# Stacked high and low parts for the local attention scores, and SGU values in two passes

### Which function is being tuned?

```python
q, k, v, z_a, u_b, v_b, z_b, g_logits = jnp.split(h @ w_in[l], SPLIT_IDX, axis=-1)
# local attention: 8 query heads, 2 key heads of 64, blocks of 128 queries, band of 256 keys, sinks
scores = jnp.einsum('bnqkgd,bnjkd->bnkgqj', qb, kb) * (1.0 / math.sqrt(HEAD_DIM))
probs = softmax(where(valid, scores, NEG) with the sink as one more logit)
out = jnp.einsum('bnkgqj,bnjkd->bnqkgd', probs, vb)
...
# chunked spatial gating (SGU): v_b is 1024 tokens x 512
vn = _layernorm(gelu(v_b), ln_g, ln_b).reshape(b, s // 128, 128, 4, 128)
sv = jnp.einsum('gts,bnsgc->bntgc', tril(w_s), vn) + b_s
y_b = gelu(u_b) * sv * silu(z_b)
```

### What was edited?

The scores of one head take two matmuls over 128 rows in place of three over 64. The rows of the stationary operand QX hold Q's high part on the 64 rows of key head r and its low part on the other 64. SKA holds K's high part on both halves, SKB holds K's low part on the rows of r and zeros elsewhere. The SGU values are projected in two passes, tiles 2 and 3 and then 0 and 1 of the slots, 256 columns a matmul, each pass in two units of four token blocks; the first unit of the first pass is issued in the last attention unit, ahead of the product that waits for the cut of the transposed probabilities. `tile_begun` is counted by these matmuls, and two tiny matmuls that only counted it are gone.

```diff
+    SKA = sb("SKA", [P, 2, 2, 2 * P], 207, F32R)
+    SKB = sb("SKB", [P, 2, 2, 2 * P], 211, F32R)
...
+    QX = sb("QX", [P, 2, 2, 4, P], 176, F32R)
...
                     for j in (2 * bank, 2 * bank + 1):
-                        _, l = three(psA[:, bank, (j % 2) * 256:(j % 2 + 1) * 256], QSH[rows_, i // 2, j, :], QSL[rows_, i // 2, j, :],
-                                     KSH[rows_, i // 2, :], KSL[rows_, i // 2, :], False, j % 2 == 1)
+                        out, q = psA[:, bank, (j % 2) * 256:(j % 2 + 1) * 256], QX[:, i // 2, r, j, :]
+                        nc.tensor.matmul(out, q, SKA[:, i // 2, r, :], start=False, stop=False)
+                        l = nc.tensor.matmul(out, q, SKB[:, i // 2, r, :], start=False, stop=j % 2 == 1)
...
                 if not (last and i == 3):
                     gemm(pe, u + (T_G + 1), u + (U_G + 1), (T_G + i + 1) % 4, (i + 1) % 2, halves=(0,))
+                else:
+                    pe_tokens(pe, T_VB, U_VB, [2, 3], 1, (0,))
                 pe.wait_ge(pt_ready, u + 1)
...
-        pe.wait_ge(prob_ready, 16)
-        nc.tensor.matmul(psA[:, 0, 0:1], mat("ident"), COLS[:, 0:1], start=True, stop=True).then_inc(tile_begun, 1)
-        pe_tokens(pe, T_VB, U_VB, [2, 3, 0, 1], 0, 4)
-        nc.tensor.matmul(psA[:, 0, 0:1], mat("ident"), COLS[:, 0:1], start=True, stop=True).then_inc(tile_begun, 3)
+        pe_tokens(pe, T_VB, U_VB, [2, 3], 0, (1,))
+        pe_tokens(pe, T_VB + 2, U_VB + 2, [0, 1], 2, (0, 1))
         for j in range(4):
-            gemm(pe, T_ZA + j, U_ZA + j, (T_ZA + j) % 4, j % 2, begun=1)
+            gemm(pe, T_ZA + j, U_ZA + j, (T_ZA + j) % 4, j % 2, begun=2 if j == 0 else 1)
...
     def act_swa(act):
         def cut(n, b):
-            nc.scalar.activation(QSH[:, b, :, :], Q[:, :, bass.ds(n * P, P)], ACT.Copy)
+            for r in range(2):
+                hs = slice(64 * r, 64 * r + 64)
+                nc.scalar.activation(QX[hs, b, r, :, :], Q[hs, :, bass.ds(n * P, P)], ACT.Copy)
             nc.scalar.activation(VSH[:, b, :, :], V[:, bass.ds(n, 2), :], ACT.Copy)
-            nc.scalar.activation(KSH[:, b, :], K[:, bass.ds(n * P, 2 * P)], ACT.Copy).then_inc(qs_high, 1)
+            for r in range(2):
+                hs = slice(64 * r, 64 * r + 64)
+                for half in range(2):
+                    l = nc.scalar.activation(SKA[64 * half:64 * half + 64, b, r, :], K[hs, bass.ds(n * P, 2 * P)], ACT.Copy)
+            l.then_inc(qs_high, 1)
...
     def act_sgu(act):
-            nc.scalar.activation(GV[:, 2 * v:2 * v + 2, :].rearrange("p a f -> p (a f)"), unit((U_VB + v) % 2), ACT.Gelu).then_inc(psum_free, 1)
+            nb, cs = slice(4 * (v % 2), 4 * (v % 2) + 4), slice(v // 2 * 2 * P, (v // 2 + 1) * 2 * P)
+            nc.scalar.activation(GV[:, nb, cs], unit((U_VB + v) % 2).rearrange("p (n f) -> p n f", n=4), ACT.Gelu).then_inc(psum_free, 1)
...
     def dve_swa(dve): cut(n, b)
             dve.wait_ge(qs_high, n + 1)
-            nc.vector.tensor_tensor(QSL[:, b, :, :], Q[:, :, bass.ds(n * P, P)], QSH[:, b, :, :].bitcast(F32), ALU.subtract)
+            for r in range(2):
+                hs, to = slice(64 * r, 64 * r + 64), slice(64 * (1 - r), 64 * (1 - r) + 64)
+                nc.vector.tensor_tensor(QX[to, b, r, :, :], Q[hs, :, bass.ds(n * P, P)], QX[hs, b, r, :, :].bitcast(F32), ALU.subtract)
             nc.vector.tensor_tensor(VSL[:, b, :, :], V[:, bass.ds(n, 2), :], VSH[:, b, :, :].bitcast(F32), ALU.subtract)
-            nc.vector.tensor_tensor(KSL[:, b, :], K[:, bass.ds(n * P, 2 * P)], KSH[:, b, :].bitcast(F32),
-                                    ALU.subtract).then_inc(qs_ready, 1)
+            for r in range(2):
+                hs = slice(64 * r, 64 * r + 64)
+                l = nc.vector.tensor_tensor(SKB[hs, b, r, :], K[hs, bass.ds(n * P, 2 * P)], SKA[hs, b, r, :].bitcast(F32), ALU.subtract)
+            l.then_inc(qs_ready, 1)
...
     def dve_sgu(dve):
-        for v in range(4):
+        for v in (2, 3):
             dve.wait_ge(psum_free, U_VB + v + 1)
-            for n in (2 * v, 2 * v + 1):
+            for n in range(4 * (v - 2), 4 * (v - 2) + 4):
                 link(nc.vector.bn_stats(BN6[:, n, :], GV[:, n, :]))
...
-    tiles = chunks(paired(q)) + [k, v] + chunks(g) + [vb[i] for i in (2, 3, 0, 1)]
+    tiles = chunks(paired(q)) + [k, v] + chunks(g) + vb
```

More of the change, by code:

```diff
@@ L116, in build @@
     K = sb("K", [P, P + S], 160)
-    KSH = sb("KSH", [P, 2, 2 * P], 164.5, F32R)
-    KSL = sb("KSL", [P, 2, 2 * P], 166.5, F32R)
+    SKA = sb("SKA", [P, 2, 2, 2 * P], 207, F32R)
+    SKB = sb("SKB", [P, 2, 2, 2 * P], 211, F32R)
     V = sb("V", [P, 1 + NB, P], 169)
@@ L121, in build @@
     M2 = sb("M2", [P, S], 180)
-    QSH = sb("QSH", [P, 2, 4, P], 176, F32R)
-    QSL = sb("QSL", [P, 2, 4, P], 180, F32R)
+    QX = sb("QX", [P, 2, 2, 4, P], 176, F32R)
     VSH = sb("VSH", [P, 2, 2, P], 184, F32R)
@@ L469, in body @@
                 u, n, r = it * 4 + i, it * 2 + i // 2, i % 2
-                rows_ = slice(64 * r, 64 * r + 64)
                 if r == 0:
@@ L506, in pe_swa, with pe_tokens @@
         body(3, False, True)
-    def pe_tokens(pe, t, u, tiles, begun, n_units, b0=None):
+    def pe_tokens(pe, t, u, tiles, begun, units, b0=None):
         width = len(tiles) * P
@@ L516, in pe_tokens @@
         pe.wait_ge(w_split, t + len(tiles))
-        for v in range(n_units):
+        for v in units:
             b = (b0 + v) % 2
@@ L922, in body @@
                                         PTH[:, :, :].rearrange("p a f -> p (a f)").bitcast(F32), ALU.subtract).then_inc(pt_ready, 1)
+        for r in range(2):
+            nc.vector.memset(SKB[64 * (1 - r):64 * (1 - r) + 64, :, r, :].bitcast(F32), 0.0)
         dve.wait_ge(kv_ready, 2)
@@ L1171, in pe_gla_head @@
             pe_gla_turn(pe, h - 1, 3)
-        pe_tokens(pe, t + 2, u["v0"], [(t + 2) % 4, (t + 3) % 4], 1, 2)
+        pe_tokens(pe, t + 2, u["v0"], [(t + 2) % 4, (t + 3) % 4], 1, (0, 1))
         pe.wait_ge(psum_free, u["k"] + 1)
```

### What did one profiled run look like?

One profiled execution on the slowest core, in us unless ns is written; L12 is line 12 of the kernel. 1 busy time (PEld: TensorE's weight loads), 2 busy tenths in 40 slices (PEclk: granted clock), 3 DMA queues, 4 the chain that ended last, 5 costly groups with the idle time before them and its releaser, 6 DMA issues.

```text
span 2421.0 us, 29634 instructions
## 1 busy us (share of the span) xinstructions
PE 2235.2 (92%) x11452; PEld 1872.8 (77%) x11452; DVE 1124.6 (46%) x1614; ACT 814.5 (34%) x1244; POOL 564.5 (23%) x292
## 2 busy tenths in 40 slices
PE   4899998999998799999899979999999999988996
PEld 4778877788887698898778868778778778766885
DVE  6953322533332633333334453565654655554444
ACT  3035543112022323323322124444454454443211
POOL 1322121333432131231233312111111111112320
PEclk9999999999999699999999989999999999998998
DMA  8111112112331211111131121011001001003101
GB/s 326 59 54 56 67 70 70 44 44 76 142 139 35 88 36 35 36 36 35 35 139 44 36 95 57 33 35 43 35 26 43 35 26 43 35 18 131 44 18 70
DMA packets 33459, 150.38 MB, mean 62 GB/s; under 512 B 3777, under 2 KB 3777, under 8 KB 31330
## 3 DMA queue, kind: packets, MB, share of 16 engines
q1 hardware_dynamic: 23840, 93.52, 11.2%
q10 hardware_dynamic: 9538, 55.68, 6.1%
HBM read 128.15 MB, written 21.04 MB: 62 GB/s over the span
## 4 chain that ended last, share of the span: by engine, by line
PE 80%; DVE 12%; issue 4%; ACT 3%; DMA 0%; DVEq 0%; POOL 0%; SPq 0%; ACTq 0%; POOLq 0%
PE psG L310 21%; PE psG L312 20%; PE psG L311 20%; PE psA L310 3%; PE psA L1737 3%; PE psA L312 2%; PE psA L311 2%; DVE FTL L2016 1%; PE psA L1721 1%; PE psA L1720 1%; PE psA L1644 1%; DVE FP L2001 1%; DVE M L860 1%; DVE AL L813 1%; PE psA L398 1%
## 5 line engine op out<-in xcount | busy, mean ns | idle before, releaser
L310 PE MATMUL psG<-AH,WH 128*128 128x512 f32 x2112 | 853.6, 404 | 63.8 <-DVE AL L813 31.2
L312 PE MATMUL psG<-AH,WL 128*128 128x512 f32 x2112 | 833.9, 395 | 0.0
L311 PE MATMUL psG<-AL,WH 128*128 128x512 f32 x2112 | 833.4, 395 | 0.0
L297 POOL TENSOR_SCALAR WH<-RAW 128x1024 fp32r<-128x1024 f32 x144 | 170.6, 1185 | 1770.0 <-PE psG L310 1294.5
L310 PEld LDWEIGHTS psG<-AH,WH 128*128 128x128 f32 x2112 | 402.9, 191 | 153.8 <-issue 27.4
L312 PEld LDWEIGHTS psG<-AH,WL 128*128 128x128 f32 x2112 | 402.4, 191 | 88.1
L311 PEld LDWEIGHTS psG<-AL,WH 128*128 128x128 f32 x2112 | 403.6, 191 | 73.5
L299 POOL TENSOR_TENSOR WL<-RAW,WH 128x1024 fp32r<-128x1024 f32 x144 | 394.0, 2736 | 12.0
L1887 ACT ACTIVATE FTH<-psA 128x512 fp32r<-128x512 f32 (+1 forms) x160 | 88.6, 554 | 201.2 <-PE psA L1737 200.5
L2016 DVE TENSOR_TENSOR FTL<-psA,FTH 128x512 fp32r<-128x512 f32 (+1 forms) x160 | 101.9, 637 | 104.3 <-ACT FTH L1887 101.6
L2001 DVE CUSTOM_DVE_ANT_0 FP<-psA,CB 128x256 f32<-128x256 f32 (+7 forms) x128 | 96.9, 757 | 70.6 <-PE psA L1723 70.2
(11 more groups left out here) (305 smaller groups left out, 2987.5 us busy)
## 6 DMA issues: line engine op xcount, KB each, us to landing
RAW<-w_tiles SPq DMA_DIRECT2D x144, 512.0 KB, 3.4
gates<-SIG ACTq DMA_DIRECT2D x16, 512.0 KB, 2.9
park<-X ACTq DMA_DIRECT2D x2, 4096.0 KB, 11.1
CB<-fox_c ACTq DMA_DIRECT2D x8, 1024.0 KB, 4.6
X<-xT SPq DMA_DIRECT2D x4, 1024.0 KB, 11.8
WADA_SCALE<-w_ada SPq DMA_DIRECT2D x1, 4096.0 KB, 23.8
WADA_SHIFT<-w_ada SPq DMA_DIRECT2D x1, 4096.0 KB, 33.7
WADA_GATE<-w_ada ACTq DMA_DIRECT2D x1, 4096.0 KB, 16.6
```

Source lines behind the costliest of these rows:

```text
L297: nc.gpsimd.tensor_scalar(WH[:, i, :], RAW[:, i % RAW_SLOTS, :], 1.0, 0.0, ALU.mult, ALU.add).then_inc(w_high, 1)
L310: first = nc.tensor.matmul(out, wh, xh, start=start, stop=False)
L311: nc.tensor.matmul(out, wh, xl, start=False, stop=False)
L312: return first, nc.tensor.matmul(out, wl, xh, start=False, stop=stop)
```

### What were the times without the change?

| what | before |
|---|---|
| median time | 2422.97 us |
| profiled execution: time / span | 2422.94 / 2421.0 us |
| TensorE busy, whole span | 2235.2 us (92%) |
| TensorE busy in 144 to 390 us (attention units) | 246.00 of 246.00 us, granted clock 1.00 |
| TensorE busy, granted clock in 447 to 453 us | 2.29 of 6.00 us, 0.85 |
| TensorE busy, granted clock in 453 to 459 us | 6.00 of 6.00 us, 0.58 |
| last SGU product of the first `z_a` tile, next tile begins | 469.22, 469.33 us |

### What was predicted before the run?

TensorE was taken to bound the attention units; scores -20, SGU steps +2.5, filled wait -2.4, last tile -5.3, first z_a wait -4.5 and longer cuts +4 summed to -26 us: 2397 us, range 2391 to 2406.

### What happened to the run time?

Run time stayed within half a per cent, down by 0.27%.

| kernel | median | ratio to before (95% interval) |
|---|---|---|
| before | 2423.22 us | |
| with the change | 2417.30 us | 0.9973 [0.9963, 0.9982] |

What follows compares the result with a forecast made beforehand.

Steps and rivals of the forecast that it cites:

- the price of the longer cut of Q, K and V on ScalarE and VectorE: Attention units: ScalarE's cut grows about 1.9 us, VectorE's 1.1; 2 us for seven units, 2 us for the first.
- Scores: Attention units: scores shrink from 2.88 to 1.65 us, 1.2 us in each of 16 units, -20 us.
- The cut in every second unit: Seven attention units: VectorE's cut moves to GpSimd's weight-tile cut, where a subtraction took 2.26 us instead of 0.68; +2 us.
- the slow case: Seven units: all five subtractions stretch 1.6 us, 7.5 us a unit, 52 us, near 2445 us; slower by over 0.2%: 0.02.
- SGU: SGU projection: narrower steps +2.5 us; filled wait -2.4, last tile cut in time -5.3, first z_a wait gone -4.5.
- The first unit: First attention unit: nothing hides the longer cut of Q, K and V there, +2 us.
- the 4 us set against them: Attention units: cost of the longer cut, 2 us for seven units together plus 2 us for the first.

### Why was the prediction wrong?

The direction was right and the size was not: 5.9 us faster instead of 26. The step that failed is one term of the sum, the price of the longer cut of Q, K and V on ScalarE and VectorE. Its mechanism had been named and is what happened: VectorE's cut falls on GpSimd's cut of a weight tile. But it was counted at 2 us for the seven attention units that cut a next block, and it cost about 17.6 us. That is what the fifteen units from the first to the last lost (239.8 us with the change) against the same kernel with only GpSimd's cut moved out of the way (222.2 us). The medians of these two kernels lie 20.0 us apart; what is outside the fifteen units is not explained here.

- **Scores, forecast -20 us.** Two 128-row matmuls in place of three 64-row ones cut a unit's scores and masks from 2.88 to 1.65 us, just as summed. With nothing in the way the fifteen units shrank from 237.9 to 222.2 us, 1.05 us each, so 16 to 17 us in all. The other 0.2 us of each unit went to the next wait: in the kernel with GpSimd's cut moved, the transposes of the probabilities start 0.43 us after the last projection matmul instead of 0.23 (363.19 to 363.62 us), since the softmax, done at 363.56 us, takes a little longer than the half projection that hides it. Most of the 1.23 us was not the four matmuls fewer (0.5 us) but the turns between 64 and 128 rows: in the trace of before the first step after the mask was 0.32 us and the next 0.22 (354.88, 355.20, 355.42 us) where 64-row matmuls in a row take 0.12. The Trainium skill, "TensorEngine Tiling (Array Packing)", section "Key Properties", says that "Changing tiling mode (not just tile) drains the TensorE"; the trace agrees with such a stall: around every turn steps were 0.09 to 0.20 us longer.
- **The cut in every second unit, forecast +2 us.** This is the main cause of the small gain. ScalarE's seven copies take 3.3 us instead of 1.25, so VectorE's subtractions, which had ended 0.3 us before GpSimd's cut of a weight tile began, now start together with it. In each of the seven units two of the five subtractions then last until just after one of GpSimd's two instructions ends: in one unit 1.44 us for one of 0.68 and 2.53 for one of 0.42, in another 2.80 for one of 0.68. The cut takes 5.5 us in place of 2.6, 2.9 us more, and its longer work had left only 1.1 us of the 2.9 us of slack. So TensorE waits 1.65 to 1.87 us in each of the seven units, 12.4 us in all. Each stop costs 0.27 us beyond its wait, since the matmuls on either side of it no longer overlap (372.12 to 374.19 us around a wait of 1.68, then a step of 0.34 us), 1.9 us in all, and behind two of the waits the clock fell, 3.4 us. Together that is the 17.6 us. With GpSimd's cut moved behind the value product, and no cut made shorter, the waits vanished and the kernel took 2397.3 us; the scores without the SGU part took 2425.6 us beside 2423.7 before, no gain at all. The prediction saw the collision and the slack and then put 2 us for it without adding them up: 10.4 us against 2.9 was written only for the slow case (the terms that it names, 8.0, 1.9 and 1.1 us, make 11.0). The truth lay between: not every subtraction stretched by 1.6 us, but two of the five, one by 0.4 to 0.9 us and one by 2.1.

  On such a collision the Trainium skill, "SBUF — State Buffer", section "Who interferes with whom", says that a VectorE instruction with two inputs in SBUF contends with a GpSimd instruction that reads SBUF, and that the order of issue decides which of the two blocks. The trace agrees: the stretched subtractions end 0.3 to 0.5 us after GpSimd's instruction. In the three units where VectorE began first, by 0.03 to 0.04 us, its first subtraction kept 0.69 us and GpSimd's copy took 1.57 to 1.58 us instead of 1.05; in the four where GpSimd began first, its copy kept 1.05 to 1.06 us. The cut of the probabilities, one of whose inputs is in PSUM, took 1.22 us beside GpSimd's as anywhere else.
- **SGU, forecast -9.7 us.** On its own it brought 8.8 us (2414.85 beside 2423.66 us). 384 steps of 0.12 us came in place of 192 of 0.227, both waits of 3.7 us and the last unit's 2.4 us are gone, and 2.5 us of new waits for the first SGU products came, as expected of the later statistics. One part did not come: with the wait before the first `z_a` tile its low clock was to go, but in the whole change a low clock returned one tile later. Behind the second of the new waits, 1.68 us, steps were 0.43 us again until 468.2 us (granted clock 0.54 in 461 to 464 us and 0.50 in 464 to 468 us).
- **The first unit, forecast +2 us.** It was 0.2 us: the half projection ahead of the first scores would have let them start at 150.68 us (its last matmul began at 150.45), the first cut was done at 150.69, and they started at 150.75, with a step of 0.34 us instead of 0.23.

So the two parts measured alone, +1.95 us for the scores and -8.8 us for the SGU projection, give the 5.9 us gain of the whole within the intervals. That the kernel with GpSimd's cut moved came out at the forecast 2397 us is partly chance: the scores brought 3 to 4 us less than counted, and the 4 us set against them were hardly spent once the collision was gone.

### What carries over to other kernels?

When an engine's work gets longer off the critical path, don't only compare its length with the slack: look at what it slides onto. Here 2 us of copies moved five small subtractions by 1.5 us onto another engine's stretch, and they took twice as long there; a look at both engines' timelines shows such a near miss (0.3 us) beforehand. The event that starts a background task is a choice too, as long as the task still ends in time: counting it one product later took 20.0 us off the new kernel, and nothing off the kernel before, whose cuts did not collide.

### What was not expected of the hardware?

Waits of under 2 us can cost TensorE its clock, but need not. Of the new kernel's seven waits for the cut of the probabilities two, of 1.86 and 1.87 us, were followed by steps of 0.43 us instead of 0.23 for 3.4 us, the lower of the two levels, 1.2 GHz; the other five, of 1.65 to 1.85 us, were not. The length of the wait alone does not decide it: with the stacked scores alone, waits of 1.85 and 1.87 us were followed by such steps and waits of 1.85 and 1.86 us were not. The new kernel by stretches, the start of one such time and the stretch after (stretch, us, busy time of TensorE, its weight loads, VectorE, ScalarE and GpSimd with instructions, granted clock, DMA share, GB/s):

```profile
276.00:280.00 4.00, 4.00 (x14) 3.37 (x15) 0.00 (x0) 1.71 (x2) 0.00 (x0) 0.62 0.09 34
280.00:284.00 4.00, 4.00 (x20) 3.39 (x19) 1.55 (x3) 2.08 (x9) 0.00 (x0) 0.96 0.00 0
```

At half clock for 3.4 us a wait costs 1.7 us more, so the two came to 3.4 us beside the 12.4 us of waits.

Of two cuts that meet, GpSimd's is stretched too: its second instruction took 2.70 to 2.72 us instead of 2.40 in all seven units, and in three of them the first took 1.57 to 1.58 us instead of 1.05.
